# Cache rows stored from on-chip memory, a copy moved ahead of a split, and two interleaved first slices in a decoder-layer kernel

### What does this kernel compute?

```python
q, k, v, u = mixer_inputs(rmsnorm(xs, norm_mix_g[l]), w_in[l])
kc = jnp.concatenate([cache_win_k[l].astype(k.dtype), k], axis=1)   # (8, 2048 + 8, 12, 64)
vc = jnp.concatenate([cache_win_v[l].astype(v.dtype), v], axis=1)
att = dilated_attention_sample(q, kc, vc, rpb_table, buf_len)       # reads 1280 of the 2048 old rows
...
s_wk.append(kc[:, -buf_len:])
s_wv.append(vc[:, -buf_len:])
```

### What does the change do?

The whole cache is no longer copied from DRAM to DRAM. The 1280 rows of keys and of values that are on chip anyway are stored from there: each key chunk by the SyncE queue behind one of the weight pairs 7 to 11 (the queue waits for the chunk first), the value block behind pair 21. The other 768 rows of each are copied in 6 pieces of 768 KB, one behind each of the pairs 7 to 12, in rows of 6144 bytes that are taken with a stride of three. The loads of key chunks 2 to 4 wait until the store of the chunk before them in their buffer has landed. In the loop over head pairs ScalarE copies the turned V out before it splits the next K slice. At the start, the first two weight slices are loaded, split and multiplied in halves that alternate, the inputs' squares are summed in another order, and the token sums come behind slice A.

The diff, cut to its core (semaphore declarations, a simpler wait in `high_part`, array shapes and the host's gathering of outputs are left out):

```diff
--- before.py
+++ after.py
@@ -82,8 +82,8 @@
 CHUNKS = KT // CHUNK
 SROWS = NH * NI
 GROUPS = SROWS // 32
-KEPT = BUF - NI
-COPIES = 6
+REST = BUF - KT * P
+REST_ROWS, COPIES = 384, 3
 
 
 ORDER = [("K", 0), ("V", 0)] + [(w, c) for c in range(2) for w in "AG"] + [("Q", j) for j in range(4)] \
@@ -97,6 +97,7 @@
 SPLIT_NO = {n: s for s, n in enumerate(SPLIT)}
 
 
+TOGETHER = 5
 RAW, MORE = 3, 3
 FFN_PAIR = SLICE["FG", 0] // 2
 LATE_RING = list(range(RAW, RAW + MORE)) + [(FFN_PAIR + i) % RAW for i in range(RAW)]
@@ -139,6 +140,8 @@
 def main_units():
     names = []
     for w, j in ORDER:
+        if (w, j) in (("A", 0), ("G", 0)):
+            continue
         if w in ("K", "V"):
             names += [(w, j, 0), (w, j, 1)]
         elif w != "D":
@@ -147,7 +150,7 @@
 
 
 def aux_units():
-    names = [("N1", 0), ("N1", 1)]
+    names = [("A", 0), ("G", 0), ("N1", 0), ("N1", 1)]
     for c in range(1, PAIRS + 1):
         names += [("VT", c - 1, i) for i in range(2)]
         if c >= 2:
...
@@ -398,26 +402,33 @@
 
                     b, turn = unit(("SPV",))
                     sp.wait_ge(full[b], turn + 1)
+                    sp.wait_ge(vs_out, 16)
                 sp.dma_start(raw[SLOT[n]][:, :, :].rearrange("p a c -> p (a c)"), A["w"][n]).then_inc(w_loaded[SLOT[n]], 16)
 
-            def load_first(i):
-
-                sp.dma_start(raw[0][:, i, :], A["w"][0][:, i * D:(i + 1) * D]).then_inc(w_loaded[0] if i else first_loaded, 16)
+            def load_first(q):
+
+                i, half = q % 2, slice(q // 2 * HD * KC, (q // 2 + 1) * HD * KC)
+                sp.dma_start(raw[0][:, i, half], A["w"][0][:, i * D + half.start:i * D + half.stop])\
+                  .then_inc(first_loaded[q] if q < 3 else w_loaded[0], 16)
 
             load_first(0)
             for k in range(KC):
                 sp.dma_start(x_all[:, k, :], A["x"][k * P:(k + 1) * P, :]).then_inc(x_in[k], 16)
-            load_first(1)
+                if k < 3:
+                    load_first(k + 1)
             for n in range(1, RAW):
                 load_pair(n)
             sp.dma_start(u_s[:, :, 0:HIST], A["hist"]).then_inc(hist_in, 16)
             sp.dma_start(A["out_hist"], A["hist_rows"]).then_inc(stored, 16)
-            copies = [(src, dst, i) for src, dst in (("ck", "out_sk"), ("cv", "out_sv")) for i in range(COPIES)]
+            copies = [(src, dst, i) for src, dst in (("ck", "out_ck"), ("cv", "out_cv")) for i in range(COPIES)]
 
             def copy_cache(pieces):
                 for src, dst, i in pieces:
-                    rows = slice(i * P, (i + 1) * P)
-                    sp.dma_start(A[dst][rows, :], A[src][rows, :]).then_inc(stored, 16)
+                    sp.dma_start(A[dst][i::COPIES, :], A[src][i::COPIES, :]).then_inc(stored, 16)
+
+            def store_keys(k):
+                sp.wait_ge(ks_in[k % 2], 16 * (k // 2 + 1))
+                sp.dma_start(A["out_ks"][k], ks_T[k % 2][:, :, :]).then_inc(ks_out[k % 2], 16)
 
             def store_k(c):
                 sp.wait_ge(k_made, 2 * c + 2)
@@ -451,8 +462,11 @@
                     store_k(1)
                 if n >= SLICE["K", 2] // 2:
 
-                    copy_cache(copies[:2])
-                    del copies[:2]
+                    copy_cache(copies[:1])
+                    del copies[:1]
+                for k in range(CHUNKS):
+                    if n == SLICE["K", 2] // 2 + k:
+                        store_keys(k)
                 for c in range(2, PAIRS):
                     if n == SLICE["K", c] // 2 + 3:
                         store_v(c - 1)
@@ -460,6 +474,9 @@
                 if n == SLICE["K", PAIRS - 1] // 2 + 4:
                     store_v(PAIRS - 1)
                     sp.dma_start(A["out_vs"], vs_new[:, :]).then_inc(stored, 16)
+                if n == SLICE["XQ", 0] // 2:
+                    sp.wait_ge(vs_in, 16)
+                    sp.dma_start(A["out_vcs"], vs[:, :, :]).then_inc(vs_out, 16)
                 if n == SLICE["FG", 4] // 2:
                     sp.wait_ge(mk_made, KC)
                     sp.dma_start(A["out_mk"], mk_T[:, :, 0:MEM_OUT]).then_inc(stored, 16)
@@ -471,6 +488,9 @@
             for i in range(2):
                 sp.wait_ge(k_out[i], 16 * PAIRS // 2)
                 sp.wait_ge(v_out[i], 16 * PAIRS // 2)
+            sp.wait_ge(ks_out[0], 16 * (CHUNKS + 1) // 2)
+            sp.wait_ge(ks_out[1], 16 * (CHUNKS // 2))
+            sp.wait_ge(vs_out, 16)
             sp.wait_ge(stored, 16 * (1 + 3 + 1 + 2 * COPIES + 2 + 2))
 
         @block.gpsimd
@@ -537,6 +557,7 @@
 
                     b, turn = unit(("SS", k - 2))
                     pool.wait_ge(full[b], turn + 1)
+                    pool.wait_ge(ks_out[k % 2], 16 * (k // 2))
                 pool.dma_start(ks_T[k % 2][:, :, :], A["ks"][k]).then_inc(ks_in[k % 2], 16)
 
             def sample_bias():
@@ -678,20 +699,39 @@
 
             pe.wait_ge(pool_set, 5)
             halves = [(0, HALF), (HALF, HALF)]
-            split_slice(("K", 0), h, halves, lambda kc: pe.wait_ge(h_lo, kc + 1))
-
-            def token_sums(kc):
-
-                if kc == 4:
-                    pe.wait_ge(summed, KC - 1)
-                    for i, (a, n) in enumerate(halves):
-                        out, ready = take("N1", i)
-                        pe.matmul(out[:, 0:n], ones[:, :], tok_inv[:, a:a + n], start=True, stop=True).then_inc(ready, 1)
-
-            split_slice(("V", 0), h, halves, token_sums)
-            for c in range(2):
-                split_slice(("A", c), h, [(0, GLU_COLS)])
-                split_slice(("G", c), h, [(0, GLU_COLS)])
+
+            def first_step(w, kc):
+
+                i = 0 if w == "K" else 1
+                if kc == 0:
+                    pe.wait_ge(first_lo, i + 1)
+                if kc == KC // 2:
+                    pe.wait_ge(*low_made(i))
+                for m, (wt, part) in enumerate(((w_hi, 0), (w_hi, 1), (w_lo, 0))):
+                    for g, (c0, cn) in enumerate(halves):
+                        out, ready = take(w, 0, g)
+                        last = pe.matmul(out[:, 0:cn], wt[i][:, kc * P:(kc + 1) * P], h[:, kc, part, c0:c0 + cn],
+                                         start=kc == 0 and m == 0, stop=kc == KC - 1 and m == 2)
+                        if kc == KC - 1 and m == 2:
+                            last.then_inc(ready, 1)
+
+            for kc in range(TOGETHER):
+                pe.wait_ge(h_lo, kc + 1)
+                first_step("K", kc)
+                first_step("V", kc)
+            for w in ("K", "V"):
+                for kc in range(TOGETHER, KC):
+                    pe.wait_ge(h_lo, kc + 1)
+                    first_step(w, kc)
+            split_slice(("A", 0), h, [(0, GLU_COLS)])
+
+            pe.wait_ge(summed, KC - 1)
+            for i, (a, n) in enumerate(halves):
+                out, ready = take("N1", i)
+                pe.matmul(out[:, 0:n], ones[:, :], tok_inv[:, a:a + n], start=True, stop=True).then_inc(ready, 1)
+            split_slice(("G", 0), h, [(0, GLU_COLS)])
+            split_slice(("A", 1), h, [(0, GLU_COLS)])
+            split_slice(("G", 1), h, [(0, GLU_COLS)])
             pe.wait_ge(xg_made, 1)
             for j in range(4):
                 dense_slice(("Q", j), xg)
...
@@ -976,7 +1013,14 @@
             act.wait_ge(pool_set, 5)
 
             act.activation(rms[:, 0:1], ones[:, 0:1], ACT.Copy)
-            high_part(("K", 0))
+
+            def first_high(q):
+
+                i, half = q % 2, slice(q // 2 * HD * KC, (q // 2 + 1) * HD * KC)
+                act.wait_ge(first_loaded[q] if q < 3 else w_loaded[0], 16)
+                act.activation(w_hi[i][:, half], raw[0][:, i, half], ACT.Copy).then_inc(hi_made if q // 2 else first_hi, 1)
+
+            first_high(0)
             act.wait_ge(vec_in, 16)
 
             def square(k):
@@ -985,22 +1029,22 @@
             for k in range(KC):
                 act.wait_ge(x_in[k], 16)
                 act.activation(h[:, k, 0, :], x_all[:, k, :], ACT.Copy, scale=vec[:, V_MIX + k:V_MIX + k + 1]).then_inc(h_hi, 1)
-                if k in (2, 4, 6):
-                    square(k // 2 - 1)
-            high_part(("V", 0))
-            for k in range(3, KC):
+                if k < 3:
+                    first_high(k + 1)
+                if 2 <= k < 6:
+                    square(k - 2)
+            for k in range(4, KC):
                 square(k)
             next_high(("K", 0))
+            next_high(("V", 0))
             for i, (a, n) in enumerate(((0, HALF), (HALF, HALF))):
                 src, done = filled(act, "N1", i)
                 act.activation(tok_inv[:, a:a + n], src[:, 0:n], ACT.Sqrt, bias=eps[:, 0:1], scale=1.0 / D).then_inc(done, 1)
-            next_high(("V", 0))
             next_high(("A", 0))
+            next_high(("G", 0))
             for c in range(2):
                 act.wait_ge(glu_g, 2 * c + 2)
                 act.activation(glu_t, glu_t, ACT.Tanh, scale=0.5).then_inc(glu_t_made, 1)
```

(54 more changed lines are left out.)

### What did one profiled run look like?

The page is one execution under the profiler, slowest core; times in us unless marked ns, Lnnn a source line. Parts: engine busy times, 40 slices in busy tenths (PEclk is TensorE's granted clock), DMA queues, the critical chain, the costliest instruction groups (busy, mean ns, idle before and its releaser), DMA issues.

```text
span 468.7 us, 8000 instructions; the slowest of 8 cores (454.5 to 468.7 us)
## 1 busy us (share of the span) xinstructions
PE 409.7 (87%) x3177; PEld 386.9 (83%) x3177; DVE 190.5 (41%) x511; ACT 130.1 (28%) x253; POOL 153.6 (33%) x202
## 2 busy tenths in 40 slices
PE   1989941999939959978999899899999999999994
PEld 1879931989929949967978899888999999999994
DVE  2895210374914955767303324361133333330002
ACT  4833202213322424332753340343220010020000
POOL 4995622527313627465461630000500000001111
PEclk9999985899967979997999999999999999999999
DMA  7947999999998999935927764991888888887701
GB/s 214 318 119 208 212 292 150 203 203 208 165 231 164 229 186 222 178 114 165 359 93 270 242 229 171 310 338 62 268 284 278 279 289 289 292 287 276 267 1 48
DMA packets 19965, 102.08 MB, mean 218 GB/s; under 512 B 4636, under 2 KB 7416, under 8 KB 11436
## 3 DMA queue, kind: packets, MB, share of 16 engines
q1 hardware_dynamic: 16368, 85.66, 60.9%
q0 software_dynamic: 3392, 15.85, 16.1%
q10 hardware_dynamic: 168, 0.06, 0.1%
HBM read 99.72 MB, written 14.40 MB: 243 GB/s over the span
## 4 chain that ended last, share of the span: by engine, by line
PE 59%; DMA 26%; DVE 4%; POOL 4%; ACT 2%; issue 2%; SPq 1%; DVEq 0%; ACTq 0%; POOLq 0%
PE bank L675 28%; DMA strip<-o_scratch_dram 17%; PE bank L659 16%; DMA raw<-w_dram 9%; PE bank L948 9%; POOL bias L571 2%; DVE tok_inv L1219 1%; ACT w_hi L967 1%; SPq L409 1%; PE bank L819 1%; POOL m_part L581 1%; DVE tok_inv L1244 1%; PE bank L734 1%; DVE w_lo L373 1%; PE bank L917 1%
## 5 line engine op out<-in xcount | busy, mean ns | idle before, releaser
L659 PE MATMUL bank<-h,w_hi 128*128 128x356 f32 (+1 forms) x448 | 98.4, 340 | 12.1 <-DVE h L1226 11.3
L675 PE MATMUL bank<-xn,raw 128*128 128x136 f32 x832 | 96.9, 279 | 0.0
L675 PEld LDWEIGHTS bank<-xn,raw 128*128 128x128 f32 x832 | 96.6, 190 | 0.0
L659 PEld LDWEIGHTS bank<-h,w_hi 128*128 128x128 f32 x448 | 79.5, 200 | 15.6 <-issue 12.2
L621 POOL TENSOR_SCALAR xn<-xT,vec 128x136 f32<-128x136 f32 x24 | 18.1, 753 | 186.3 <-DVEq L1439 186.2
L967 ACT ACTIVATE w_hi<-raw 128x1024 fp32r<-128x1024 f32 x32 | 33.6, 1055 | 117.6 <-DMA raw<-w_dram 73.6
L373 POOL TENSOR_TENSOR w_lo<-raw,w_hi 128x1024 fp32r<-128x1024 f32 x18 | 43.3, 2404 | 60.9 <-ACT w_hi L967 60.8
L659 PE MATMUL bank<-h,w_lo 128*128 128x356 f32 (+1 forms) x224 | 58.7, 333 | 0.0
L659 PE MATMUL bank<-m_part,w_hi 128*128 128x256 f32 x256 | 49.4, 293 | 7.4 <-POOL m_part L581 4.5
L659 PEld LDWEIGHTS bank<-m_part,w_hi 128*128 128x128 f32 x256 | 40.9, 196 | 9.0 <-POOL m_part L581 4.8
L675 PE MATMUL bank<-mixT,raw 128*128 128x136 f32 x352 | 41.7, 279 | 0.9 <-issue 0.9
(11 more groups left out here) (194 smaller groups left out, 464.1 us busy)
## 6 DMA issues: line engine op xcount, KB each, us to landing
raw<-w_dram SPq DMA_DIRECT2D x63, 1024.0 KB, 6.6
out_sk_dram<-ck_dram SPq DMA_DIRECT2D x6, 1020.0 KB
out_sv_dram<-cv_dram SPq DMA_DIRECT2D x6, 1020.0 KB
ks_T<-ks_dram POOLq DMA_DIRECT2D x5, 768.0 KB, 27.2
vs<-vs_dram POOLq DMA_DIRECT2D x1, 3840.0 KB, 18.1
strip<-e_scratch_dram POOLq DMA_DIRECT2D x12, 256.0 KB, 11.5
x_all<-x_dram SPq DMA_DIRECT2D x8, 356.0 KB, 9.4
strip<-o_scratch_dram POOLq DMA_DIRECT2D x12, 96.0 KB, 18.2
```

What stands on the lines that cost most here:

```text
L659: last = pe.matmul(out[:, 0:cn], wt[i][:, w], rhs[:, kc, part, c0:c0 + cn], start=kc == 0 and m == 0, stop=kc == KC - 1 and m == 2)
L675: last = pe.matmul(out[:, 0:OT], w[:, kc * P:(kc + 1) * P], rhs[:, kc, 0:OT], start=kc == 0, stop=kc == KC - 1)
```

### How fast was the old version?

| | before |
|---|---|
| time, median of 3 runs (lowest to highest) | 468.17 us (466.67 to 468.7) |
| the profiled execution: its own time, span of its slowest core (core 7) | 470.53 us, 468.7 us |
| TensorE matmul busy | 409.7 us (87%) |
| VectorE, ScalarE, GpSimd busy | 190.5, 130.1, 153.6 us |
| moved by DMA | 102.08 MB, mean 218 GB/s |
| HBM read, written | 99.72 MB, 14.40 MB |
| bias strip, the smaller part: issue to landing, median | 18.2 us (96 KB) |
| key chunk: issue to landing, median | 27.2 us (768 KB) |
| value block: issue to landing | 18.1 us (3840 KB) |

### Faster or slower?

Run time went down by 3.9%.

The kernel after takes 449.8 us (448.76 to 456.01, 5 runs) against 468.17 us before (466.67 to 468.7, 5 runs): a ratio of 0.961, 95% interval 0.957 to 0.964, or 18 us less. The sum had said 453 us. A few runs of any of these kernels are some per cent longer, mostly with a lower granted clock on one die; the times in this document are medians of all runs, and a ratio given with an interval is that of the runs that are not so lengthened. The slowest core of the profiled run, core 2, has a span of 448.0 us.

A forecast was written before the change was run, and what follows sets the result against it. The prediction took the attention stage to be bound by DMA. From 468.2 us it subtracted 20 us for waits, clock and start and added 5 us for the value store and SyncE queue, giving 453 us, range 443 to 465.

The forecast's parts named there:

- The attention stage is bound by DMA: Attention stage: waits run through late weights and bias strips, with DMA engines full at 226 and 217 GB/s.
- The bytes moved stay the same: Whole kernel: 12240 KB of copies become 4608 KB of copies, 3840 KB of key stores and 3840 KB of value stores.
- the stage is lighter by the 3.9 MB that leave it, about 18 us of DMA time: Attention stage: the value store moves behind pair 21, taking 3792 KB away, about 18 us of DMA time at 217 GB/s.
- ScalarE's order held TensorE for 28.0 us: Attention stage: TensorE waits 28.0 us for turned V while ScalarE awaits K weights; 16 us of it counted as saved.
- Together 19 us from waits and clock in the stage: Attention stage: copy order and lighter DMA load together save 16 us of turned-V waits and 3 us of clock loss.
- The interleaved start is worth 1 us: Kernel start: saves at most the 1.9 us token-sum wait and a little more, then meets late weights; 1 us counted.
- The value store costs 2 us later on: Behind pair 21: the value store meets weight loads where DMA is already 0.78 busy; a loss of 2 us counted.
- The SyncE queue stands before key chunks, 3 us: SyncE queue: waits for key chunks ahead of weight loads and the K and V stores; a loss of 3 us counted.
- 16 us net forecast for the stage: Attention stage: 16 us from waits and 3 us from clock, less 3 us for the SyncE queue.

### Why was the prediction right, and where its steps were not?

The kernel became 18 us faster, 449.8 us for a forecast of 453 within 443 to 465. **The main cause is that 7.9 MB of the cache output are written from on-chip memory instead of being copied from DRAM to DRAM.** With the same bytes at the same places of the queue, but copied from DRAM, and everything else of the change kept but the waits for the chunks and for the on-chip buffers, the kernel took 1.006 of the time of before (1.002 to 1.009) for 0.961: the whole gain is gone. That kernel was still 20 us ahead of before at the end of the attention stage, through the bytes that leave it, the new order and the new start; but only 0.2 us ahead at the down projection, as the values, copied, held up the weights there. The copies take more of the DMA engines: the SyncE queue's 85.7 MB cost 285.4 us of all 16 engines on the slowest core before, 285.7 us with everything from DRAM, and 259.4 us after the change; by the medians of the cores 283.2, 283.7 and 260.7 us. Spread over the 7.86 MB (7680 KB) whose source differs this is 3.3 us per MB, or 2.9 by the medians. Whether the engines or the memory's read side set that price is open: HBM reads fall by 7.8 MB along with it, and no run parts the two.

Point by point:

- *The attention stage is bound by DMA, and the change relieves it.* Right. The lead at its end is 28.0 us (median of the cores). The transfers of the change alone give 0.971 of the time, and a lead of some 23 us there, read against the kernel before on a chip with more clock.
- *The bytes moved stay the same; the stage is lighter by the 3.9 MB that leave it, about 18 us of DMA time.* **This is the step that failed.** Bytes that leave were counted, and that is true in part: moving 4080 KB of plain copies out of the stage brought its end forward by 14.7 us. But a copy and a store were held to cost the same: the fall in HBM reads was named, and its price put at nothing. The 3840 KB of keys that stay in the stage are worth 7.9 us there by their source alone (its end at 188.3 us with copies, 180.3 us with stores). And moving by itself gains nothing: with those plain copies moved the whole kernel took 1.023 of the time of before.
- *ScalarE's order held TensorE for 28.0 us, and turning it round cures much of that.* The wait was real, its cause mostly elsewhere. Alone the new order gave 0.998 of the time. ScalarE then met the next late transfer: the 64 KB store of an earlier V, 36.1 us from issue to landing, held it 35.5 us on one core. Once the transfers are light (that store lands in 10.0 us) the order adds some 4 us by the medians, 0.963 for 0.971. Not all of the lateness goes: ScalarE still splits the K slice ahead of the softmax, so on one core of the kernel after it waited 14.7 us for those weights, VectorE 13.4 us for the softmax, and TensorE 10.0 us for the queries that VectorE makes next; before, this last wait was 0.8 us.
- *Together 19 us from waits and clock in the stage, less 3 us for the SyncE queue.* Too small: 25.4 us were won inside the stage. The 7.9 us of the kind of transfer were missing from the sum.
- *The interleaved start is worth 1 us.* The first scores begin 2.6 us earlier by the cores' medians; without the new start the time is 0.963 of before for 0.961 with it, which fits 1 us but can't be told from nothing.
- *The value store costs 2 us later on.* Mis-sized: 7.3 us between the cross-attention queries and the down projection. With the store left out nothing is given back there, and the time is 0.941 of before by its two fastest runs and 0.952 by the median of its five. One new wait for weights of 2.9 to 7.3 us by core is its visible part. TensorE's rows had shown 1.6 us idle in a window with a DMA share of 0.78, and 3.9 MB do not fit into what is left of such a window.
- *The SyncE queue stands before key chunks, 3 us.* It stood 52.1 us in all on the slowest core, but it had not been free before either: issuing the cache copies held the same queue for about 76 us before, and issuing copies and cache stores for about 32 us after (medians of the cores 66 and 26 us). So the weights behind the first key chunk were issued only 3.2 us later than before and landed 6.7 us earlier, and TensorE idled 3.4 us behind them. The price of standing was not measured by itself.

The two errors of size, 16 us net forecast for the stage where 25.4 were won, and 2 us given back where it was 7.3, had opposite signs; so 453 came out near 449.8 partly by luck. The price left out for the kind of transfer and the price left too low for the store hid each other.

The Trainium skill, page "DMA: Bandwidth & Descriptors", section "Queues, rings and completion order", says that each DMA engine takes the descriptors of one queue in ring order and alternates between queues packet by packet. The trace agrees: before, 64 KB of V on the SyncE queue, behind the copies, had a median landing of 35.9 us, while 96 KB of bias strip on the GpSimd queue took 18.2 us beside the same copies; after, they took 10.0 and 11.1 us.

### What carries over to other kernels?

Where data that must be written out passes through on-chip memory anyway, store it from there: here that was worth the whole gain. The bytes that the DMA moved did not show it, being the same; the fall in HBM reads and the queue's share of the engines divided by its bytes did. When a wait is named after an engine that itself waits for a transfer, ask what the next transfer in line is before reordering the engine. And before moving bytes to a stage with room, weigh them against that room in us: 3.9 MB into a stage with a DMA share of 0.78 cost 7 us as a store and 18 us as a copy.

### What did the runs show of the hardware that was not expected?

The same queue, with the same 85.7 MB, took 285.7 us of all 16 DMA engines with the copies from DRAM to DRAM and 259.4 us with 7.9 MB of them as stores from on-chip memory. Leaving 3.93 MB of that store out took it to 56.0% of 445.0 us, 249.2 us for 81.78 MB; that makes 10.2 us for 3.93 MB, 2.6 us per MB, for the store and, with the 3.3 us from above, an estimate of 5.9 us per MB for a copy, over twice as much. Small transfers feel it most: the 64 KB store of V fell from 35.9 to 10.0 us.
